# Two-layer hybrid diffusion step: the last three expert pairs return through TensorE, five pairs' rows are loaded beside the last weights, and the square-root table is loaded ahead of the squares

**Profiler page.** How to read it: one execution, slowest core, us unless ns; L and a number is a source line. 1 busy time by engine, 2 the same in 40 slices (tenths; PEclk the granted TensorE clock), 3 DMA queues, 4 the chain that set the end, 5 groups by cost and what they waited for, 6 DMA issues and landing times.

```text
span 1920.3 us, 21005 instructions
## 1 busy us (share of the span) xinstructions
PE 1716.0 (89%) x8006; PEld 1014.9 (53%) x8006; DVE 984.2 (51%) x2072; ACT 339.9 (18%) x768; POOL 352.8 (18%) x454
## 2 busy tenths in 40 slices
PE   5997999899889979999869999998988998899983
PEld 2654656666556646454346465665665554544432
DVE  2586748868855640110045585788786652210103
ACT  2124510010010031110012461100100102211102
POOL 0000108707700000000000001582573000000000
PEclk8997999999999989999969999998998999899997
DMA  9242032042045436999931300411413443399992
GB/s 401 91 159 88 7 129 95 19 163 88 35 181 219 166 142 265 419 430 428 399 150 69 134 1 28 176 44 66 175 45 128 190 197 149 155 405 430 429 422 119
DMA packets 30204, 356.90 MB, mean 186 GB/s; under 512 B 4368, under 2 KB 5616, under 8 KB 8208
## 3 DMA queue, kind: packets, MB, share of 16 engines
q1 hardware_dynamic: 26416, 341.65, 43.6%
q0 software_dynamic: 2816, 7.51, 1.0%
q10 hardware_dynamic: 864, 6.29, 0.8%
HBM read 346.49 MB, written 11.04 MB: 186 GB/s over the span
## 4 chain that ended last, share of the span: by engine, by line
PE 77%; DMA 9%; DVE 7%; issue 5%; ACT 2%; SPq 0%; DVEq 0%; ACTq 0%; POOLq 0%
PE bank L893 43%; PE bank L549 10%; DMA sb_slabs<-in_W 5%; PE bank L1187 5%; PE bank L520 4%; PE bank L578 4%; PE bank L1036 2%; DMA sb_arena<-in_W 2%; PE bank L1145 2%; PE bank L949 2%; PE bank L1128 1%; DVE sb_arena L1590 1%; DMA sb_arena<-ybuf 1%; PE bank L1272 1%; DVE sb_arena L1566 1%
## 5 line engine op out<-in xcount | busy, mean ns | idle before, releaser
L893 PE MATMUL bank<-sb_arena,sb_slabs 128*128 128x384 f32 (+3 forms) x2016 | 695.4, 502 | 6.1 <-ACT sb_arena L1508 5.1
L893 PEld LDWEIGHTS bank<-sb_arena,sb_slabs 128*128 128x128 f32 (+2 forms) x2016 | 383.3, 194 | 275.6 <-issue 59.5
L1590 DVE SCALAR_TENSOR_TENSOR sb_arena<-sb_slabs,sb_cv,sb_arena 128x512 f32<-128x512 f32 x280 | 187.2, 745 | 0.0
L1942 POOL DMA_INDIRECT ybuf<-sb_arena,sb_idx x16 | 15.9, 991 | 837.0 <-ACT sb_arena L642 837.0
L549 PE MATMUL bank<-sb_slabs,sb_arena 128*64 128x512 f32 x544 | 154.3, 594 | 0.0
L549 PE MATMUL bank<-sb_arena 128*64 128x512 f32 x480 | 142.7, 602 | 12.6 <-DMA sb_arena<-in_W 7.9
L1187 PE MATMUL bank<-sb_arena 128*128 128x128 f32 x768 | 107.5, 287 | 34.3 <-issue 28.3
L1187 PEld LDWEIGHTS bank<-sb_arena 128*128 128x128 f32 x768 | 100.4, 199 | 54.4 <-issue 41.5
L520 PEld LDWEIGHTS bank<-sb_arena 128*128 128x128 f32 x768 | 91.5, 200 | 18.1 <-issue 11.4
L520 PE MATMUL bank<-sb_arena 128*128 128x128 f32 x768 | 94.5, 285 | 6.5 <-DVE sb_arena L675 6.5
L1566 DVE RECIPROCAL sb_arena<-sb_arena 128x384 f32<-128x384 f32 x22 | 56.1, 2549 | 82.3 <-ACT sb_arena L1342 82.3
(11 more groups left out here) (225 smaller groups left out, 2062.5 us busy)
## 6 DMA issues: line engine op xcount, KB each, us to landing
sb_slabs<-in_W SPq DMA_DIRECT2D x114, 2048.0 KB, 13.2
sb_arena<-in_W SPq DMA_DIRECT2D x42, 2048.0 KB, 17.5
sb_slabs<-in_W SPq DMA_DIRECT2D x6, 1024.0 KB, 7.5
sb_arena<-ybuf ACTq DMA_DIRECT2D x6, 1024.0 KB, 7.0
sb_slabs<-in_W SPq DMA_DIRECT2D x2, 1152.0 KB, 9.4
sb_xT<-in_xT SPq DMA_DIRECT2D x1, 1536.0 KB, 12.4
out_y<-sb_arena SPq DMA_DIRECT2D x2, 768.0 KB, 3.3
sb_con<-in_con SPq DMA_DIRECT2D x1, 833.0 KB, 4.6
```

Of the source, the lines that this page charges most:

```text
L893: mm = nc.tensor.matmul(out, lhsT=w, rhs=a, start=(i == 0), stop=(i == n - 1))
L1590: ins = V.scalar_tensor_tensor(sums[:, g, 0:n], w[:, k, 0:n], cv[:, 2 * k + g:2 * k + g + 1], sums[:, g, 0:n], ALU.mult, ALU.add)
```

**Timings so far.**

| what | us |
|---|---|
| median of 3 runs | 1916.47 |
| the runs | 1911.09, 1916.47, 1921.84 |
| the profiled execution | 1922.2 |
| its span, first to last instruction | 1920.3 |
| TensorE busy in the span | 1716.0 |
| VectorE busy in the span | 984.2 |

**Task.**

```python
def hier_moe(h, wg, bg, we, be, e_gate, e_up, e_down):
    t = h.reshape(b * n, d)
    ...                                     # top-1 group of 4, top-2 experts in it, softmax weights ew
    combine = jnp.einsum('tk,tke->te', ew, jax.nn.one_hot(eid, N_EXPERTS))
    hg = jnp.einsum('td,edf->tef', t, e_gate)
    hu = jnp.einsum('td,edf->tef', t, e_up)
    act = jax.nn.silu(hg) * hu * combine[..., None]
    return jnp.einsum('tef,efd->td', act, e_down)

def trunk_layer(x, ...):
    ...
    h = rms_norm(x, n2) * (1 + sc2) + sh2
    x = x + g2 * hier_moe(h, ...)
```

**Modification.**

- Pairs 0 to 4 go on as before (`SENT = PAIRS - 3 = 5`). Pairs 5, 6 and 7 aren't scattered, and have no `destinations` and `indices`. Instead VectorE overwrites their `pick` with the same matrix times the routing weights (`weighted`), TensorE transposes it to slots x tokens (`turn_back`, 3 transposes, after turn(p+1)), ScalarE copies it (`weights_back`), and TensorE multiplies the pair's rows by it (`add_back`, 8 multiplications with 384 columns, one for each channel tile). VectorE adds each result to `xT` (`add_rows`, two instructions for each tile).
- Pairs 5 and 6 do this inside the loop, at p = 6 and p = 7. After the loop TensorE does the transposes of `ytok`, and only then turn_back(7), down(7) and add_back(7); `x_ready` comes from add_rows(7).
- ScalarE's queue loads the rows of pairs 0 to 4 in loop step 6 (`rows_load`), when gather(7) has read `htok`, instead of after the last scatter.
- Since a token's row may now never be scattered, GpSimd's queue writes zeros over all of `ybuf` (3 pieces of 1 MB, from the unused half of a slab in HBM) at the start of each layer, ahead of the caches' loads.
- `pick` has three buffers instead of two; the scatters' semaphores are shared by the layers.
- `squares_x` begins with a root of one element, so the square root's table is loaded there (in all norms but the first).

The diff, cut:

```diff
+SENT = PAIRS - 3
...
             for p in range(1, PAIRS):
                 up(p)
                 if p + 1 < PAIRS:
                     gather(p + 1)
-                    destinations(p + 1)
+                    if p + 1 < SENT:
+                        destinations(p + 1)
                 down(p - 1)
                 turn(p)
-            down(PAIRS - 1)
+                if p > SENT:
+                    turn_back(p - 1)
+                    add_back(p - 1)
             for t in range(TT):
                 pe.wait_ge(*made("ysum" + W_, t))
...
+            turn_back(PAIRS - 1)
+            down(PAIRS - 1)
+            add_back(PAIRS - 1)
...
+            def turn_back(p):
+                key = ("bk", l, p)
...
+                for t in range(TT):
+                    mm = nc.tensor.transpose(ps[:, t * P:(t + 1) * P], pick[:, p % 3, t, :], con[:, IDN:IDN + P])
+            def add_back(p):
+                pe.wait_ge(*made("rows_out", (l, p)))
+                pe.wait_ge(*freed_by(("bk", l, p)))
+                for j in range(KT):
...
+                    mm = nc.tensor.matmul(ps[:, 0:T], lhsT=yg[:, p % 2, j * P:(j + 1) * P], rhs=back[:, p % 2, :], start=True, stop=True)
...
+            def rows_load():
+                sc.wait_ge(*full(("ga", l, PAIRS - 1, 1)))
...
+                for t in range(TT):
+                    sc.dma_start(ytok[:, t, :, :], ybuf[l][2 * P * t:2 * P * (t + 1), :].rearrange("(p k) d -> p k d", k=2)).then_inc(dma_ytok[l][t], 16)
...
                 rows_out(p - 1)
                 turned(p)
+                if p == SENT + 1:
+                    rows_load()
+                if p > SENT:
+                    weights_back(p - 1)
+            rows_first()
+            weights_back(PAIRS - 1)
             rows_out(PAIRS - 1)
...
+            def add_rows(p):
+                for j in range(KT):
...
+                    for g, a, b in GROUPS:
+                        ins = V.scalar_tensor_tensor(xT[:, j, a:b], held(key)[:, a:b], mod[:, l, 5 * KT + j, g:g + 1], xT[:, j, a:b], ALU.mult, ALU.add)
+                    ins.then_inc(*(signal("x_ready", (l + 1, 1, j)) if p == PAIRS - 1 else frees(key)))
...
                 if p:
                     rows_out(p - 1)
-            rows_out(PAIRS - 1)
+                if p > SENT:
+                    add_rows(p - 1)
...
+            rows_out(PAIRS - 1)
+            add_rows(PAIRS - 1)
...
             def squares_x(l, which):
...
+                if l or which == 2:
+                    col = 8 + 2 * l + which
+                    nc.scalar.activation(small[:, col:col + 1], eps[:, 0:1], ACT.Sqrt)
...
             for l in range(DEPTH):
                 if l:
                     po.wait_ge(*made("x_ready", (l, 1, KT - 1)))
+                blank = A["W"][index_of[l, "qc0"], :, SLAB // 2:SLAB].rearrange("p (k d) -> p k d", k=2)
+                for t in range(TT):
+                    po.dma_start(ybuf[l][2 * P * t:2 * P * (t + 1), :].rearrange("(p k) d -> p k d", k=2), blank).then_inc(dma_blank, 16)
                 po.dma_start(keysA[:, :, T:KEYS], A["kcT"][l]).then_inc(dma_cache, 16)
...
-                for p in range(PAIRS):
+                po.wait_ge(dma_blank, 16 * TT * (l + 1))
+                for p in range(SENT):
```

More of the change, by code:

```diff
@@ L341, in program @@
         dma_out = sem("dma_out")
-        dma_y = [[sem(f"dma_y{l}{i}") for i in range(2)] for l in range(DEPTH)]
+        dma_y = [sem(f"dma_y{i}") for i in range(2)]
+        dma_blank = sem("dma_blank")
         dma_ytok = [[sem(f"dma_ytok{l}{t}") for t in range(TT)] for l in range(DEPTH)]
@@ L635, in rows_out @@
                 if p >= 2:
[L636 removed]
+                    sc.wait_ge(dma_y[p % 2], 16 * (l * ((SENT + 1 - p % 2) // 2) + min(p // 2, (SENT + 1 - p % 2) // 2)))
+                if p >= SENT + 2:
+                    sc.wait_ge(*full(("yb", l, p - 2, KT - 1)))
                 key = ("y", l, p, 0)
@@ L647, in act_short, with weights_back @@
             turned(0)
+            def weights_back(p):
+                key = ("bk", l, p)
+                sc.wait_ge(*full(key))
+                nc.scalar.activation(back[:, p % 2, :], held(key)[:, 0:T], ACT.Copy).then_inc(*frees(key))
             for p in range(1, PAIRS):
@@ L668, in picks @@
             def picks(p):
-                if p >= 2:
-                    ve.wait_ge(*full(("ds", l, p - 2)))
+                if p >= 3:
+                    ve.wait_ge(*full(("ds", l, p - 3)))
                 for t in range(TT):
@@ L736, in dve_short @@
                     key = ("yt", l, t, g)
+                    for j in range(4 * g, 4 * g + 4):
+                        ve.wait_ge(*freed_by(("yb", l, PAIRS - 2, j)))
                     ve.wait_ge(*full(key))
@@ L1633, in norm @@
                 ve.wait_ge(*(made("h_ready", (l, 1, KT - 1)) if which == 1 else made("scaled", (l, KT - 1))))
-                V.memset(small[:, 8:9], 0.0).then_inc(*frees(("nb", l, which)))
+                V.memset(small[:, 4:5], 0.0).then_inc(*frees(("nb", l, which)))
             def normalise(l, key, dst, name, col, r):
```

59 lines of the change are left out of this document (40 added, 19 removed).

**Predicted.** Bound by TensorE in the middle, by DMA bandwidth where the change adds bytes. Zeros +7.3, table -1.4, layers' ends +2.2 sum to +8.1 us on the median 1916.5: 1924.6 us, range 1911 to 1935.

**Effect.** Run time stayed within half a per cent, up by 0.27%.

| | before | after |
|---|---|---|
| median, us (20 runs each) | 1917.28 | 1921.91 |
| range of the runs, us | 1911.09 to 1921.84 | 1915.36 to 1927.99 |
| ratio after / before, 95% interval | | 1.0027 [1.0015, 1.0039] |
| the profiled execution, us | 1922.2 | 1915.82 |

By the interval the changed kernel is 3 to 7 us slower, which is less than the 0.5% (9.6 us) that counts as a change here; the forecast was 1924.6. From the first projection to the first transposes of the attention weights (L1128, now L1207), where both kernels do the same work, before took 122.6 us and after 118.4; the mean granted clock over the span was 0.945 and 0.960. So spans of two profiles can't be subtracted here.

A forecast was written before the change was run, and what follows sets the result against it.

The forecast's parts named there:

- rival (c): At the start: the zeros are hidden, served late or in small turns; 1917.3 us, no change; chance 0.13.
- Zeros: At the start: 3.15 MB of zeros at 429 GB/s push back the weight slabs by 7.3 us; layer 1 costs 0.
- (a): At the start: the zeros cost two turns, reading and writing, +7.3 us more; 1931.9 us, slower; chance 0.13.
- Table: At the two second norms: the early table load gains 0.7 us each, -1.4 in all; nothing by itself at layers' ends.
- Step 6: Loop step 6: the rows' load, 7.3 us less a dropped scatter's 0.9, makes the slabs of down(6) come 6.4 us later.
- TensorE's own lower bound: Ahead of down(6): TensorE's new work, 7.6 us less 2.9 of old wait as cover, makes it 4.7 us late.
- rival (d): Step 6: the rows' load doesn't hold up down(6), TensorE's 4.7 us count; 1.7 less a layer, 1921.2 us; chance 0.06.
- The sign that the prediction set: Layer 0: down(6) starts some 7.3 + 6.4 us later than before, with a wait for DMA in front of it.
- From down(6) to the last `x_ready`: Layer's end: the new chain of copies, additions, sums, transposes and down(7) takes 28.25 us against 33.0, 4.7 less.
- The norm: After a layer's end: with TensorE just busy, the norm's sum takes 2.27 us instead of 2.83, 0.6 less.
- rival (b): Layer's end: TensorE's clock stays low through it, about 3.5 us a layer; 1931.6 us; chance 0.17.
- the layers' ends: Both layers' ends: 6.4 later, 4.7 and 0.6 less, so +1.1 us each, +2.2 together.

The follow-up runs named there:

- a_zeros_late: Changed kernel with the zeros issued in mid-layer, behind GpSimd's loads of the scan's states, instead of at the layer's start: 1913.37 us, ratio 0.9963 to the kernel before.
- b_zeros: Kernel before plus only the three writes of zeros at each layer's start: 1927.06 us, ratio 1.0047 to the kernel before.
- a_load_late: Changed kernel with the loads of the rows of pairs 0 to 4 issued behind the loop instead of in step 6: 1920.54 us, ratio 1.0016 to before.
- a_no_table: Changed kernel without the one-element roots that load the square root's table early: 1924.84 us, ratio 1.0043 to the kernel before.
- a_again: The changed kernel run once more, unaltered: 1921.34 us, ratio 1.0012 to the kernel before.
- b_table: Kernel before plus only the early one-element root in all norms but the first: 1912.24 us, ratio 0.9977 to the kernel before.
- a_order: Changed kernel with row sums and transposes ahead of down(7), and pairs 6 and 7 summed in one set of banks: 1915.24 us, ratio 0.9980 to before.
- a_best: Changed kernel with both edits, those of a_zeros_late and a_order: 1905.15 us, ratio 0.9925 to the kernel before.
- a_best_mid: a_best with the rows' loads issued behind gate(7) and down(7) ahead of the transposes of ytok: 1922.35 us, ratio 1.0027 to the kernel before.

**Why the prediction was right, step by step.**

The total came out near: +8.1 forecast, +2.3 to +5.2 measured (ratios 1.0012 and 1.0027). That is in part luck, since terms were mis-sized with opposite signs: the zeros cost some 2 us more than forecast, and the rest of the change, forecast at +0.8 (rival (c)), is -7.1 [-10.0, -4.4] in a_zeros_late.

- **Zeros, +7.3 with bounds 0 and 14.6.** Right in kind: neither hidden (c) nor two turns (a). In size +9.0 by the runs of b_zeros, 8.7 to 10.5 by landmarks. What was mis-sized is the price of one byte: 429 GB/s was the rate of loads, and with HBM-to-HBM packets among them the full engines moved 315 in the mean from 10 to 20 us. In layer 1 they cost nothing, as predicted. The Trainium skill's limit of some 358 GB/s of HBM for a core ("DMA: Bandwidth & Descriptors", section "Specifications"), by which the prediction estimated 17.6 us, isn't borne out by the 9.0 us of b_zeros either.
- **Table, -1.4.** 0.72 and 0.73 at the two second norms, as worked out. The runs say -4.4 [-6.3, -2.3], which the places don't explain; this stays open.
- **Step 6, down(6) 6.4 later.** Means of the profiles named under a_load_late: 218.3 to 224.2 us in layer 0 and 218.9 to 225.5 in layer 1, so +5.9 and +6.5. TensorE's own lower bound was put at 4.7 and is 1.8 to 3.0, so rival (d) would have been worth 1.7 to 2.9 us more a layer than the prediction gave it. The sign that the prediction set, a wait for slabs in front of down(6), is there in six of the eight layers of these profiles (1.9 to 6.0 us) and missing in two, where the low clock made TensorE as late. So the size is right, and the cause, that the load holds up the slabs, holds for most layers but not for all.
- **From down(6) to the last `x_ready`, 28.25.** 27.8 in both layers of after, a_zeros_late and a_no_table, 29.1 and 27.8 in a_again. The sum leaves out down(6) itself, which took 8.8 us in both layers before and 7.1 in layer 0 and 8.8 in layer 1 now. That isn't the change: it is 7.1 or 8.8 in profiles of either end (7.1 in layer 0 of b_table, 8.8 in both layers of a_zeros_late). The granted clock from 940 to 945 was 0.66 before and 1.00 after.
- **The norm, 0.6 less a layer.** The term that was furthest off. From the norm's start to layer 1's first projection it is 5.6 to 5.9 us in five profiles with the new end (those four and a_load_late) and 8.3 to 8.75 in three with the old, so 2.8 less; the last norm gives 1.2. The prediction took 2.27 for the sum, from the second norm, and nothing for the spread. But the sum of the second norm ran at a granted clock of 1.00 and stood 0.26 us at a time for ScalarE's squares, so its 2.27 isn't the price at a better clock. The sum took 1.57 here and the spread 1.12, at the full clock, where before they took 2.83 and 2.00; that is 2.1 of the 2.8. a_no_table has it too (5.9), b_table has not (8.3): it comes from the busy TensorE ahead, not from the table. This is rival (b) with its sign turned round. (The window with 0.53 that the prediction puts behind the idle stretch lies inside it: TensorE starts again at 969.30.)

From the first gather to the last `x_ready` the four profiles with the new end have a mean of 259.8 us in layer 0 and 261.8 in layer 1, the three with the old end 259.8 and 260.5. With the norms, -2.8 and -1.2, the layers' ends are -2.8 and +0.1, together -2.7 where +2.2 was forecast. With +9.0 for the start and -1.4 for the table that makes +4.9, inside what was measured. The means have a doubt of 1 to 2 us each (layer 0 of the four runs from 257.8 to 261.4), so this agreement isn't sharp; with the runs' -4.4 for the table it would be +1.9. Without the zeros the places give -2.7 - 1.4 = -4.1, and a_zeros_late -7.1: some 3 us that the places don't show, as many as b_table's runs have too much, and where they are stays open. So the layers' ends did become shorter, and the zeros at the start took some three times that.

Of what the prediction named and did not count: VectorE's sums behind add_rows(6), and down(7) behind the sums, were put down as the order of the work with their 3.85 and 7.1 us. a_order took 5.6 us a layer out of this stretch. It changed the order and took 16 additions, 6.4 us of VectorE, out as well; no run separates the two.

**What to carry to other kernels.**

Ask of a new transfer not only how many bytes it has but in which stretch of the DMA share it is issued: 3.15 MB cost 9 us in a stretch with share 1.00 and nothing that could be seen 200 us later. When a round trip is taken off the end of a stage, write down the new chain and look for work on it that could be done earlier or together with other work; here moving three sums and their transposes, and adding two pairs in one set of banks, gave 5.6 us a layer, where the removal of the round trip had given 5.2. Take the price of a short stage from a row at the clock that the new neighbours will leave, in both directions.

**What was not expected of the hardware.**

- DMA engines at the same busy share (0.97 and 1.00) moved 315 GB/s from 10 to 20 us with HBM-to-HBM packets among them, 426 without; from 5 to 10 us there was no such difference (409 and 413).
- The last of three loads of 1 MB took 8.9 us to land with no slabs behind it, 14.3 with the next layer's slabs and 26.4 beside the last expert slabs.
- VectorE stood for 3.3, 3.7 and 3.5 us with nothing to wait for at the start of layer 1 in a_order, a_best and a_best_mid, and for under 0.4 us in the changed kernel, a_again, a_zeros_late and a_load_late, with the same instructions at that place. What it does there stays open; no run here takes it apart. The end of that stretch is 1.7 to 1.9 us behind a packet of 8 KB that the traces call an instruction's, in all three; but such packets come at about that place in the others too. It is worth some 3.5 us of a_best.
